# RWKV preparation split into two stages in neighbouring halves, with the set loads on ACT's queue

## The chip, the cores and the metric

The kernel runs on one core of a Trainium2 chip. The metric is the device time of one execution in microseconds, the median of several runs; lower is better. The core has five engines that each work through their own list of instructions in order and wait for one another by semaphores: PE (matrix products), DVE (vector), ACT (scalar functions and copies), POOL and SP. DMA transfers are issued from the queues of SP, ACT and POOL.

## The reference

The program computes two layers of one network on 512 latent and 256 context positions of width 2048. The first layer projects the normalised input and gives one half of the channels to a gated delta rule and the other half to an RWKV-7 recurrence, then projects back; the second layer has windowed attention and a wide convolution. The change touches the RWKV recurrence alone. It has 16 heads of 64 channels and runs once forward and once backward (d = 0, 1). In the reference it is one step per position:

```
sa = -einsum('bhvk,bhk->bhv', state, kk_t)
state = state * w_t + sa[..., None] * b_t + v_t[..., None] * k_t
o_t = einsum('bhvk,bhk->bhv', state, r_t)
```

## The kernel before

The heads are worked off as 8 pairs (a pair fills 128 partitions). A pair is cut in two halves, each of six chunks of 64 positions in either direction; the halves are numbered 0 to 15, and an even half is the first of its pair. Instead of 64 steps a chunk has a few 64 by 64 products, and for that each half needs a preparation: from the keys KA, BX, CX that SP loads, PE forms the products of a triangular matrix LT (`products`, L2086); the 16 by 16 diagonal blocks of it are inverted on DVE; and three rounds of products on PE merge them to the inverse TT of the 64 by 64 matrices (`turn_back` L2122, `left` L2134, `right` L2145, with DVE between them at L2378 and L2385). Five further groups of 48 or 16 small products on PE, BT, CT, LC, MB and MC (L2110), are copied by ACT (L2266) or masked by DVE (L2348).

The inversion of the blocks takes a way round over memory. ACT copies LT (L2257), SP and ACT store its blocks (L1061), SP loads them turned (L1069), DVE makes 30 small operations on them (15 steps, L1117 and L1119) and a last copy (L1081), SP stores the inverse (L1088) and loads it (L1095), and DVE spreads it to blocks of TT (L2353), which PE's first turn needs.

A scan over one half is a loop of six chunks. In each, PE forms W from the state (L2177), ACT copies the correction (L2283), PE forms SA (L2197), DVE copies it (L2410), PE forms the new state's share (L2202), and DVE updates the state (L2414). Between these stand three fills per chunk, so 18 slots per scan, in which all engines do the preparation of the next half: slot n runs `prepare(a, n)` for half a beside the scan of half a - 1. Constants say in which slot each step stands (`R_BT`, `R_STEPS`, `R_SPREAD`, `R_NEXT` and so on). Since the engines work in order, a step in a slot also holds up the recurrence behind it on its engine.

Three other things run in the slots. The output of a finished pair (`heads_out`) is done in the first scan of the next pair, on DVE in slots 0, 2, 4 and 9; its last part (L2438, L2440) raises `r_y`. DVE also adds up shares of a later product, 16 adds per scan (`later`, L2398), whose 256 KB operands POOL loads into four buffers (L2028); `LATER` says in which slots. And POOL loads the set of the next half (RX, KX, V, eg; `load_set`), while SP loads the gate rows bv and z of a pair (`load_rest`, L2041 and L2042) and the keys of the next half (`load_a`, L2036). SP's loop waits for `r_q`, the end of the groups that read the old keys, before it loads new ones:

```
for a in range(2 * PAIRS):
    if a + 1 < 2 * PAIRS:
        sp.wait_ge(S["r_q"], a * 6 + 6)
        load_a(a + 1)
    blocks_back(a)
    if a + 1 < 2 * PAIRS:
        blocks_there(a + 1)
    if a % 2 == 0 and a:
        load_rest(a // 2 - 1)
```

After the last scan's fill the delta rule's stage begins (`delta_start`); its loads follow the loop above on SP.

Of the kernel before, what the change touches and what calls it, by code (L numbers as in the profile page):

```python
# [28 lines left out]
PAIRS = 8  # L29
# [4 lines left out]
UN = 6  # L34
# [989 lines left out]
def column_tile(pe, e, done, lat, ready, each=None):  # L1024
# [19 lines left out]

STEPS = 15
LATE = 4
LATER = {0: 1, 3: 1, 6: 2, 7: 2, 8: 3, 9: 1, 10: 2, 13: 2, 16: 1, 17: 1}
R_STEPS = {1: range(0, 4), 2: range(4, 7), 3: range(7, 10), 4: range(10, 13), 5: range(13, 15)}
R_TURNED, R_DONE, R_SPREAD, R_NEXT = 1, 5, 9, 14
R_BT, R_CT, R_LC, R_MB, R_MC = 0, 1, 2, 6, 7  # L1050
R_TURN, R_LEFT, R_RIGHT = (10, 13, 16), (11, 14), (12, 15)
R_ORDER_OF = {name: n for n, name in enumerate(
    ("BT", "CT", "LC", "MB", "MC", "turn0", "left1", "right1", "turn1", "next", "left2", "right2", "turn2"))}

# [862 lines left out]
def phase_rwkv(nc, e):  # L1919
# [85 lines left out]
    def outs_by(m):  # L2005

        return m // 2 * 32 + (8 if m % 2 == 0 else 32)

    def states_by(m, j):

        return m // 2 * 13 + m % 2 * 6 + j + 1

    with nc.Block() as block:
        @block.gpsimd
        def _(pool):

            for n, name in enumerate(("r_y", "r_st")):
                pool.memset(unused[:, n:n + 1], 0.0).then_inc(S[name], 1)  # L2018
            for x in range(256):
                if x % 16 == LATE and x // 16 < 2 * PAIRS - 1:  # L2020
                    a = x // 16 + 1
                    if a >= 2:
                        pool.wait_ge(S["r_o"], outs_by(a - 2))
                        pool.wait_ge(S["r_s"], states_by(a - 2, UN))
                    load_set(pool, a, S["r_lp"])
                if x >= LATE:
                    pool.wait_ge(S["r_lu"], x - LATE + 1)
                pool.dma_start(late[:, x % LATE], io["w_ada"][8 + x // 16, :, x % 16]).then_inc(S[f"r_lw{x % LATE}"], 16)  # L2028

        @block.sync  # L2030
        def _(sp):
            def load_a(a, of=(0, 1, 2)):

                for q in of:
                    dst = (KA, BX, CX)[q]
                    sp.dma_start(dst[:].rearrange("p d u t -> p (d u t)"),  # L2036
                                 rk_d[a // 2, a % 2, q].rearrange("p d u t -> p (d u t)")).then_inc(S["r_la"], 16)

            def load_rest(i):
                sp.wait_ge(S["r_y"], 1 + i)  # L2040
                sp.dma_start(bv[:], rb_d[i]).then_inc(S["r_lb"], 16)  # L2041
                sp.dma_start(z[:], rz_d[i]).then_inc(S["r_lb"], 16)  # L2042

            def blocks_there(a):

                sp.wait_ge(S["r_pa"], a * 2 + 2)
                blocks_out(sp, e, S, "r", a, LT[a % 2], range(4))
                blocks_in(sp, e, S, "r", a, LBr, LB)

            def blocks_back(a):  # L2050

                inverse_out(sp, e, S, "r", a, ZBr, ZB)
                inverse_in(sp, e, S, "r", a, Z)

            load_a(0, (0, 1))
            sp.dma_start(bmask, io["base16"]).then_inc(S["r_b16"], 16)
            blocks_there(0)
            for a in range(2 * PAIRS):
                if a + 1 < 2 * PAIRS:
                    sp.wait_ge(S["r_q"], a * 6 + 6)  # L2060
                    load_a(a + 1)
                blocks_back(a)
                if a + 1 < 2 * PAIRS:
                    blocks_there(a + 1)
                if a % 2 == 0 and a:
                    load_rest(a // 2 - 1)
            load_rest(PAIRS - 1)
            delta_sync(sp)

        @block.tensor  # L2070
        def _(pe):
# [17 lines left out]
            def group(a, name):  # L2089


                hh, o = a % 2, bank(a, name)
                if name == "BT":
                    if a:
                        pe.wait_ge(S["r_t"], a * NT)
                    pe.wait_ge(S["r_pa"], a * 2 + 2)
                elif name == "CT":
                    if a:
                        pe.wait_ge(S["r_tt"], a * NT)
                elif name == "LC":  # L2100
                    pe.wait_ge(S["r_pe"], a * 2 + 1)
                elif name == "MB":
                    pe.wait_ge(S["r_pe"], a * 2 + 2)
                    set_there(pe, a)
                else:
                    pe.wait_ge(S["r_pd"], a * 3 + 1)
                left, right = {"BT": (BX, None), "CT": (CX, None), "LC": (CX, KA), "MB": (BX, RX[hh]), "MC": (CX, RX[hh])}[name]
                for d in range(2):
                    for u in range(NL[hh] if name in ("MB", "MC") else UN):
                        last = [pe.matmul(o[hs, d, u], left[hs, d, u], istk[hs] if right is None else right[hs, d, u],  # L2110
                                          start=True, stop=True) for hs in HEADS]
                done(last, "r_p" if right is None else "r_q")
# [13 lines left out]
            def left(a, l):  # L2126

                o = bank(a, f"left{l}")
                if l == 1:
                    pe.wait_ge(S["r_pd"], a * 3 + 3)  # L2130
                for d in range(2):
                    pe.wait_ge(S["r_tt"], a * NT + (l - 1) * 2 + d + 1)
                    for u in range(UN):
                        last = [pe.matmul(o[hs, d, u], LT[a % 2][hs, d, u], T[hs, d, u], start=True, stop=True) for hs in HEADS]  # L2134
                    done(last, "r_x")

            def right(a, l):

                o = bank(a, f"right{l}")
                if l == 2 and a + 1 < 2 * PAIRS:  # L2140
                    pe.wait_ge(S["r_pa"], (a + 1) * 2 + 2)
                for d in range(2):
                    pe.wait_ge(S["r_xs"], a * NX + (l - 1) * 2 + d + 1)
                    for u in range(UN):
                        last = [pe.matmul(o[hs, d, u, 0:32], TT[a % 2][hs, d, u], Xs[hs, d, u], start=True, stop=True) for hs in HEADS]  # L2145
                    done(last, "r_u")

            def prepare(a, n):


                for at, name in ((R_BT, "BT"), (R_CT, "CT"), (R_LC, "LC"), (R_MB, "MB"), (R_MC, "MC")):
                    if n == at:
                        group(a, name)
                if n == R_NEXT and a + 1 < 2 * PAIRS:
                    products(a + 1)
                if n in R_TURN:
                    turn_back(a, R_TURN.index(n))
                if n in R_LEFT:
                    left(a, R_LEFT.index(n) + 1)
                if n in R_RIGHT:  # L2160
                    right(a, R_RIGHT.index(n) + 1)
# [83 lines left out]
        def _(act):  # L2245
# [31 lines left out]
            def scan(i, hh, fill):  # L2277
                m = i * 2 + hh
                for j in range(UN):
                    act.wait_ge(S["r_w"], m * 12 + 2 * j + 2)  # L2280
                    if j:
                        act.wait_ge(S["r_sa"], m * 12 + 2 * j)
                    act.activation(W[:], W_, ACT.Copy, scale=-1.0).then_inc(S["r_wc"], 1)  # L2283
                    for n in range(3 * j, 3 * j + 3):
                        fill(n)

# [40 lines left out]
        def _(dve):  # L2327
# [26 lines left out]
                                  Z[:].rearrange("p d u j -> p (d u) j").unsqueeze(2).to_broadcast([P, 2 * UN, 4, 16]),  # L2354
                                  bmask[:, 8:12].unsqueeze(1).unsqueeze(3).to_broadcast([P, 2 * UN, 4, 16]), ALU.mult).then_inc(S["r_t"], 2)

            def prepare(a, n, first=False):

                if n == 0:
                    begin_blocks(dve, S, "r", a, ZB, first)  # L2360
                if n == R_TURNED:
                    blocks_turn(dve, S, "r", a, LBr, LB)
                for q, (at, name) in enumerate(((R_LC, "LC"), (R_MB, "MB"), (R_MC, "MC"))):
                    if n == at:
                        group(a, name, q)
                for k in R_STEPS.get(n, ()):
                    step_blocks(dve, S, "r", a, k, LB, ZB, tm)
                if n == R_DONE:
                    inverse_turn(dve, S, "r", a, ZBr, ZB)
                if n == R_SPREAD:  # L2370
                    spread(a)
                if n in R_LEFT:
                    l = R_LEFT.index(n) + 1
# [68 lines left out]
            def pair(i, more, first=False):  # L2442
                def fill0(n):
                    if n in OUT_DVE and not first:
                        heads_out(i - 1, OUT_DVE.index(n))
                    prepare(i * 2 + 1, n)

                def fill1(n):
                    if more:
                        prepare(i * 2 + 2, n)  # L2450
                    else:
                        delta_start(0, n)

# [4 lines left out]
                scan(i, 1, fill1)  # L2458

            for n in range(18):  # L2460
                prepare(0, n, True)
            pair(0, True, True)
            for i in range(1, PAIRS - 1):
                pair(i, True)
# [878 lines left out]
```

## Time and profile before

| what | us |
|---|---|
| median of 3 runs | 3698.22 (3694.42 to 3699.43) |
| the profiled execution | 3692.63 |
| its span, first to last instruction | 3690.8 |
| PE busy / DVE busy / ACT busy in the span | 3144.2 / 1990.8 / 1033.9 |
| mean granted clock of PE | 0.924 |

The profile is of one execution. A busy time is the sum over an engine's instructions; a wait is idle time of an engine before an instruction, put down to the one that ended it. Memory tiles have the names of the program's areas: `arena_r` is the working area of the RWKV stage, `tp` the banks in which PE puts the preparation's products, `xu` those of the recurrence, `pjl` and `pjc` those of the output.

### The profile page before, as it was taken

The page shows a single profiled execution, that of the slowest core. Times are in us where ns is not written, and L with a number is a line of the kernel's source. Part 1 is how long each engine was busy: PE and PEld are TensorE (multiplying, and loading weights), DVE is VectorE, ACT ScalarE, POOL GpSimd, SP SyncE. Part 2 cuts the span into 40 slices and gives each one's busy share as a digit, 9 for nine tenths or more (in the row PEclk, how much of TensorE's full clock was granted, in tenths as well). Part 3 has the DMA queues.
Part 4 walks back from the last instruction along what each step waited for, and adds up shares of the span by engine and source line. Part 5 has one row for each costly group of instructions (what it writes and reads, how often), then busy time and mean ns, then how long its engine had stood idle before and what let it go on. Part 6 is the DMA issues. An engine that isn't in the chain of part 4 may idle for free. (4 is left out here: it accounts for less than half of the span.)

```text
span 3690.8 us, 68228 instructions
## 1 busy us (share of the span) xinstructions
PE 3144.2 (85%) x28936; PEld 2597.5 (70%) x28936; DVE 1990.8 (54%) x3438; ACT 1033.9 (28%) x1649; POOL 736.6 (20%) x581
## 2 busy tenths in 40 slices
PE   8769999998999947666776778997997999998897
PEld 1158888886888846666666668886775777886484
DVE  2543555564555435555555656885103489887223
ACT  1313555453433311111111112322103433422202
POOL 0000000000000002122221200000664344465183
PEclk9879999998999978788887889998998999999998
DMA  9122434435454534444454534332623222221321
GB/s 393 58 67 66 150 119 142 134 116 166 150 185 157 157 120 152 133 152 144 131 155 139 165 95 150 118 93 75 217 86 120 75 80 82 79 85 64 113 95 72
DMA packets 263469, 465.88 MB, mean 126 GB/s; under 512 B 110480, under 2 KB 157040, under 8 KB 256800
## 3 DMA queue, kind: packets, MB, share of 16 engines
q1 hardware_dynamic: 217280, 365.12, 30.5%
q0 software_dynamic: 24336, 83.08, 6.9%
q10 hardware_dynamic: 21584, 13.77, 1.3%
q8 instruction: 208, 3.41, 0.4%
q14 instruction: 61, 0.50, 0.0%
HBM read 382.86 MB, written 81.63 MB: 126 GB/s over the span
## 5 line engine op out<-in xcount | busy, mean ns | idle before, releaser
L1038 PE MATMUL pjl<-high,w_high 128*128 128x512 f32 x816 | 328.3, 402 | 25.1 <-DVE low L2604 16.6
L1039 PE MATMUL pjl<-low,w_high 128*128 128x512 f32 x816 | 320.7, 393 | 0.0
L1040 PE MATMUL pjl<-high,w_low 128*128 128x512 f32 x816 | 320.3, 393 | 0.0
L2028 POOL DMA_DIRECT2D arena_r<-in_w_ada x256 | 138.7, 542 | 673.8 <-DVE arena_r L2398 617.2
L3034 DVE SCALAR_TENSOR_TENSOR arena<-arena,par 128x512 f32<-128x512 f32 x232 | 266.2, 1148 | 6.8
L1170 DVE TENSOR_TENSOR wl_in<-ring,wh_in 128x1024 fp32r<-128x1024 f32 x136 | 164.3, 1221 | 133.1 <-ACT wh_in L1163 133.1
L1021 POOL TENSOR_TENSOR w_low<-ring_o,w_high 128x1024 fp32r<-128x1024 f32 x88 | 221.8, 2520 | 6.9
L1151 PE MATMUL pjl<-h_high,wh_in 128*128 128x512 f32 x544 | 214.8, 395 | 9.2 <-DVE wl_in L1170 9.2
L2674 POOL TENSOR_TENSOR w_low<-ring_o,w_high 128x1024 fp32r<-128x1024 f32 x64 | 169.6, 2651 | 253.7 <-ACT w_high L2863 253.0
L2018 POOL MEMSET unused<- 128x1 f32 x2 | 0.1, 100 | 1102.7 <-POOLq L196 1102.7
L1151 PE MATMUL xu<-h_high,wh_in 128*128 128x512 f32 x544 | 220.2, 405 | 0.0
L1019 POOL TENSOR_TENSOR w_high<-ring_o,cst 128x1024 fp32r<-128x1024 f32 x88 | 172.2, 1956 | 235.9 <-PE pjl L1040 87.1
L1151 PE MATMUL xu<-h_high,wl_in 128*128 128x512 f32 x544 | 215.1, 395 | 0.0
L2122 PE MATMUL tp<-cst,arena_r 64*64 64x64 f32 x2304 | 96.4, 250 | 139.0 <-DVE arena_r L2353 137.2
L1151 PE MATMUL pjl<-h_high,wl_in 128*128 128x512 f32 x544 | 214.5, 394 | 0.0
L1151 PE MATMUL xu<-h_low,wh_in 128*128 128x512 f32 x544 | 213.9, 393 | 0.0
L1151 PE MATMUL pjl<-h_low,wh_in 128*128 128x512 f32 x544 | 213.5, 393 | 0.0
L2398 DVE SCALAR_TENSOR_TENSOR arena_r<-arena_r,csk 128x512 f32<-128x512 f32 x240 | 179.2, 747 | 61.0 <-DMA arena_r<-in_w_ada 53.4
L1038 PEld LDWEIGHTS pjl<-high,w_high 128*128 128x128 f32 x816 | 154.9, 190 | 70.2 <-issue 25.9
L2122 PEld LDWEIGHTS tp<-cst,arena_r 64*64 64x64 f32 x2304 | 90.9, 164 | 141.4 <-issue 141.4
L1040 PEld LDWEIGHTS pjl<-high,w_low 128*128 128x128 f32 x816 | 154.9, 190 | 33.4
L1039 PEld LDWEIGHTS pjl<-low,w_high 128*128 128x128 f32 x816 | 155.0, 190 | 32.5 <-issue 1.7
(469 smaller groups left out, 7359.0 us busy)
## 6 DMA issues: line engine op xcount, KB each, us to landing
ring<-in_w_lr SPq DMA_DIRECT2D x136, 512.0 KB, 4.1
arena_r<-in_w_ada POOLq DMA_DIRECT2D x256, 256.0 KB, 3.7
arena<-in_w_ada SPq DMA_DIRECT2D x32, 1024.0 KB, 11.7
ring_o<-in_w_out SPq DMA_DIRECT2D x64, 512.0 KB, 3.6
ring_o<-in_w SPq DMA_DIRECT2D x64, 512.0 KB, 3.5
arena_r<-rk_d SPq DMA_DIRECT2D x47, 384.0 KB, 4.5
rk_d<-arena_p SPq DMA_DIRECT2D x72, 192.0 KB, 1.9
arena_p<-gate_rows SPq DMA_DIRECT2D x32, 386.0 KB, 6.2
```

Of the source, the lines that this page charges most:

```text
L1019: pool.tensor_tensor(h, w, one, ALU.mult).then_inc(S[done + "h"], 1)
L1021: pool.tensor_tensor(l, w, h.bitcast(F32), ALU.subtract).then_inc(w_used, 1)
L1038: pe.matmul(lat, wh[:, c], ah, start=kk == 0, stop=False)
L1039: pe.matmul(lat, wh[:, c], al, start=False, stop=False)
L1040: last = pe.matmul(lat, wl[:, c], ah, start=False, stop=kk == KT - 1)
L1151: last = pe.matmul(lat, w[:, s, k], a[:, kk, 0:LAT], start=first, stop=final)
L1170: dve.tensor_tensor(e["wl"][:, n % RING], e["ring2"][:, n % 2], e["wh"][:, n % RING].bitcast(F32), ALU.subtract).then_inc(S["p_split"], 1)
L2028: pool.dma_start(late[:, x % LATE], io["w_ada"][8 + x // 16, :, x % 16]).then_inc(S[f"r_lw{x % LATE}"], 16)
L2122: last = [pe.matmul(o[hs, d, u], T[hs, d, u] if l else TT[a % 2][hs, d, u], istk[hs], start=True, stop=True) for hs in HEADS]
L2398: dve.scalar_tensor_tensor(a, late[:, k % LATE], c, a, ALU.mult, ALU.add).then_inc(S["r_lu"], 1)
L2674: pool.tensor_tensor(e["parts"][1][:, s % 2], ring[:, s].rearrange("p k c -> p (k c)"), e["parts"][0][:, s % 2].bitcast(F32), ALU.subtract ...
L3034: link(dve.scalar_tensor_tensor(ca[:], x[:, o:o + LAT], w[:, o:o + 1], ca[:], ALU.mult, ALU.add))
```

## The change

The preparation of a half is cut in two stages that lie in neighbouring scans. During the scan of half m, slots 0 to 12 hold the groups, the spread and the merging of half m + 1 and, in slot 8, the products of half m + 2; slots 12 to 17 hold the block inversion of half m + 2. Before, all of one half's preparation lay in one scan, with the inversion in slots 1 to 5, the spread in slot 9 and the next products in slot 14. The order of the groups and of the bank use, the slots of the late adds and the semaphores that PE waits for follow. SP now sends each half's inverse back as soon as it is there and before it waits for the next keys; its loading of the gate rows stands at the head of an even half's turn of the loop. The set of half m + 1 is issued by ACT, after its first copy of the correction in scan m, no longer by POOL. In scan 0 the first three slots also hold the inversion for half 1.

```diff
-LATER = {0: 1, 3: 1, 6: 2, 7: 2, 8: 3, 9: 1, 10: 2, 13: 2, 16: 1, 17: 1}
-R_STEPS = {1: range(0, 4), 2: range(4, 7), 3: range(7, 10), 4: range(10, 13), 5: range(13, 15)}
-R_TURNED, R_DONE, R_SPREAD, R_NEXT = 1, 5, 9, 14
-R_BT, R_CT, R_LC, R_MB, R_MC = 0, 1, 2, 6, 7
-R_TURN, R_LEFT, R_RIGHT = (10, 13, 16), (11, 14), (12, 15)
+LATER = {0: 1, 1: 2, 5: 2, 6: 1, 7: 2, 8: 2, 9: 2, 10: 1, 11: 1, 17: 2}
+R_STEPS = {12: range(0, 3), 13: range(3, 6), 14: range(6, 9), 15: range(9, 12), 16: range(12, 15)}
+R_BT, R_CT, R_LC, R_MB, R_MC, R_SPREAD, R_NEXT, R_TURNED, R_DONE = 0, 2, 1, 3, 4, 4, 8, 12, 17
+R_TURN, R_LEFT, R_RIGHT = (5, 9, 12), (6, 10), (7, 11)
...
-                if x % 16 == LATE and x // 16 < 2 * PAIRS - 1:
-                    a = x // 16 + 1
-                    if a >= 2:
-                        pool.wait_ge(S["r_o"], outs_by(a - 2))
-                        pool.wait_ge(S["r_s"], states_by(a - 2, UN))
-                    load_set(pool, a, S["r_lp"])
...
-            for a in range(2 * PAIRS):
-                if a + 1 < 2 * PAIRS:
-                    sp.wait_ge(S["r_q"], a * 6 + 6)
-                    load_a(a + 1)
+            blocks_back(0)
+            for a in range(1, 2 * PAIRS):
+                if a % 2 == 0:
+                    load_rest(a // 2 - 1)
+                sp.wait_ge(S["r_q"], a * 6)
+                load_a(a)
+                blocks_there(a)
                 blocks_back(a)
-                if a + 1 < 2 * PAIRS:
-                    blocks_there(a + 1)
-                if a % 2 == 0 and a:
-                    load_rest(a // 2 - 1)
...
                     act.activation(W[:], W_, ACT.Copy, scale=-1.0).then_inc(S["r_wc"], 1)
+                    if j == 0 and m + 1 < 2 * PAIRS:
+                        load_set(act, m + 1, S["r_lp"])
...
                 def fill0(n):
                     if n in OUT_DVE and not first:
                         heads_out(i - 1, OUT_DVE.index(n))
+                    if first and n < 3:
+                        for q in range(R_TURNED + 2 * n, R_TURNED + 2 * n + 2):
+                            blocks(1, q)
                     prepare(i * 2 + 1, n)
+                    if more:
+                        blocks(i * 2 + 2, n)
 
                 def fill1(n):
                     if more:
                         prepare(i * 2 + 2, n)
+                        blocks(i * 2 + 3, n)
```

The new `blocks(a, n)` on DVE holds what `prepare` held of the inversion: the memset and the turn in slot 12, three steps in each of slots 12 to 16, and the last copy in slot 17.

## Rows read from the trace of the kernel before

**Rows 1.** Stretches: scans 1, 2 to 13, and 14; PE, PEld, DVE, ACT, POOL busy, clock.
```profile
1423.10:1473.80 50.70, 36.52 (x984) 35.46 (x980) 27.65 (x80) 7.21 (x17) 10.74 (x20) 0.80 0.46 142
1473.80:2088.70 614.90, 421.70 (x11912) 408.69 (x11910) 348.95 (x956) 103.28 (x223) 130.60 (x240) 0.82 0.47 144
2088.70:2140.60 51.90, 34.60 (x873) 32.88 (x868) 31.95 (x79) 11.79 (x20) 8.62 (x16) 0.84 0.51 164
```

**Rows 2.** PE's waits in scans 2 to 13: total us, times, longest.
```profile
PE tp L2122 <- DVE arena_r L2353: 104.6, 12, 10.0
```

**Rows 3.** Timeline of scan 4, inversion to first turn: start, duration, engine, line.
```profile
1585.68 0.28 DVE L1081 COPY arena_r<-arena_r 48x256 f32<-48x256 f32 x1
...
1590.49 1.29 SPq L2036 DMA_DIRECT2D arena_r<-rk_d  x3
...
1591.83 0.95 SPq L1088 DMA_DIRECT2D zb_d<-arena_r  x2
...
1598.95 1.85 SPq L1095 DMA_DIRECT2D arena_r<-zb_d  x4
...
1603.46 0.96 DVE L2353 TENSOR_TENSOR arena_r<-arena_r 128x768 f32<-128x768 f32 x1 [1.67 <-DMA arena_r<-zb_d]
...
1604.56 0.69 PE L2122 MATMUL tp<-cst,arena_r 64*64 64x64 f32 x8 [8.92 <-DVE arena_r L2353]
```

**Rows 4.** Timeline, links of the recurrence: state to key product, correction to SA.
```profile
1593.84 0.28 DVE L2414 TENSOR_TENSOR arena_r<-xu,arena_r 128x128 f32<-128x128 f32 x1
1594.18 0.45 PE L2177 MATMUL xu<-arena_r 64*64 64x64 f32 x8 [1.90 <-DVE arena_r L2414]
...
1620.41 0.28 ACT L2283 ACTIVATE arena_r<-xu 128x128 f32<-128x128 f32 x1 [3.56 <-issue]
...
1620.74 0.45 PE L2197 MATMUL xu<-arena_r 64*64 64x64 f32 x8 [0.26 <-ACT arena_r L2283]
```

**Rows 5.** DVE's groups by form in scans 2 to 13: busy us, mean ns.
```profile
L2348 DVE TENSOR_TENSOR arena_r<-tp,arena_r 128x768 f32<-128x768 f32 x24 | 22.9, 955 | 25.2 <-PE tp L2110 25.2
```

**Rows 6.** Timeline of scan 4: a group at either clock, and two late adds.
```profile
1586.30 2.48 PE L2110 MATMUL tp<-arena_r 64*64 64x64 f32 x48
...
1588.86 1.56 PE L2110 MATMUL tp<-arena_r 64*64 64x64 f32 x48
...
1592.32 1.60 DVE L2398 SCALAR_TENSOR_TENSOR arena_r<-arena_r,csk 128x512 f32<-128x512 f32 x2
```

**Rows 7.** Timeline before scan 0: first and last of 30 block operations.
```profile
1338.13 0.18 DVE L1117 TENSOR_TENSOR arena_r<-arena_r 112x15 f32<-112x15 f32 x1
...
1345.88 0.17 DVE L1119 TENSOR_TENSOR arena_r<-arena_r 112x15 f32<-112x15 f32 x1
```

**Rows 8.** Timeline of scan 4: stores of LT's blocks on ACT, loads turned on SP.
```profile
1616.88 3.43 ACTq L1061 DMA_DIRECT2D lb_d<-arena_r  x4
...
1621.75 1.64 SPq L1069 DMA_DIRECT2D arena_r<-lb_d  x2
```

**Rows 9.** DMA issues of several stretches: count, KB each, median us to landing.
```profile
arena_r<-rk_d SPq DMA_DIRECT2D x1, 384.0 KB, 3.1
...
arena_r<-rk_d SPq DMA_DIRECT2D x1, 384.0 KB, 6.4
...
arena_r<-lb_d SPq DMA_DIRECT2D x24, 48.0 KB, 2.3
...
arena_r<-gate_rows SPq DMA_DIRECT2D x4, 256.0 KB, 9.5
...
arena_r<-re_d ACTq DMA_DIRECT2D x1, 6.0 KB, 11.8
...
arena_r<-re_d POOLq DMA_DIRECT2D x12, 6.0 KB, 5.5
```

**Rows 10.** Timeline of scan 4: the last part of a pair's output.
```profile
1600.26 0.74 DVE L2438 SCALAR_TENSOR_TENSOR arena_r<-pjl,arena_r 128x512 f32<-128x512 f32 x1
1601.04 0.75 DVE L2440 SCALAR_TENSOR_TENSOR arena_r<-arena_r 128x512 f32<-128x512 f32 x1
```

More of the change, by code:

```diff
@@ L1046 @@
 LATE = 4
-LATER = {0: 1, 3: 1, 6: 2, 7: 2, 8: 3, 9: 1, 10: 2, 13: 2, 16: 1, 17: 1}
-R_STEPS = {1: range(0, 4), 2: range(4, 7), 3: range(7, 10), 4: range(10, 13), 5: range(13, 15)}
-R_TURNED, R_DONE, R_SPREAD, R_NEXT = 1, 5, 9, 14
-R_BT, R_CT, R_LC, R_MB, R_MC = 0, 1, 2, 6, 7
-R_TURN, R_LEFT, R_RIGHT = (10, 13, 16), (11, 14), (12, 15)
+LATER = {0: 1, 1: 2, 5: 2, 6: 1, 7: 2, 8: 2, 9: 2, 10: 1, 11: 1, 17: 2}
+R_STEPS = {12: range(0, 3), 13: range(3, 6), 14: range(6, 9), 15: range(9, 12), 16: range(12, 15)}
+R_BT, R_CT, R_LC, R_MB, R_MC, R_SPREAD, R_NEXT, R_TURNED, R_DONE = 0, 2, 1, 3, 4, 4, 8, 12, 17
+R_TURN, R_LEFT, R_RIGHT = (5, 9, 12), (6, 10), (7, 11)
 R_ORDER_OF = {name: n for n, name in enumerate(
-    ("BT", "CT", "LC", "MB", "MC", "turn0", "left1", "right1", "turn1", "next", "left2", "right2", "turn2"))}
+    ("BT", "LC", "CT", "MB", "MC", "turn0", "left1", "right1", "next", "turn1", "left2", "right2", "turn2"))}
 def blocks_out(eng, e, S, q, a, LT, of):
@@ L2095, in group @@
                         pe.wait_ge(S["r_t"], a * NT)
-                    pe.wait_ge(S["r_pa"], a * 2 + 2)
-                elif name == "CT":
+                elif name == "LC":
                     if a:
                         pe.wait_ge(S["r_tt"], a * NT)
-                elif name == "LC":
+                    else:
+                        pe.wait_ge(S["r_pa"], 2)
+                elif name == "CT":
                     pe.wait_ge(S["r_pe"], a * 2 + 1)
                 elif name == "MB":
-                    pe.wait_ge(S["r_pe"], a * 2 + 2)
+                    pe.wait_ge(S["r_pd"], a * 3 + 1)
                     set_there(pe, a)
                 else:
-                    pe.wait_ge(S["r_pd"], a * 3 + 1)
+                    pe.wait_ge(S["r_pe"], a * 2 + 2)
                 left, right = {"BT": (BX, None), "CT": (CX, None), "LC": (CX, KA), "MB": (BX, RX[hh]), "MC": (CX, RX[hh])}[name]
@@ L2130, in left @@
                     pe.wait_ge(S["r_pd"], a * 3 + 3)
+                elif a + 1 < 2 * PAIRS:
+                    pe.wait_ge(S["r_pa"], (a + 1) * 2 + 2)
                 for d in range(2):
@@ L2139, in right @@
                 o = bank(a, f"right{l}")
-                if l == 2 and a + 1 < 2 * PAIRS:
-                    pe.wait_ge(S["r_pa"], (a + 1) * 2 + 2)
                 for d in range(2):
@@ L2148, in prepare @@
             def prepare(a, n):
-                for at, name in ((R_BT, "BT"), (R_CT, "CT"), (R_LC, "LC"), (R_MB, "MB"), (R_MC, "MC")):
+                for at, name in ((R_BT, "BT"), (R_LC, "LC"), (R_CT, "CT"), (R_MB, "MB"), (R_MC, "MC")):
                     if n == at:
@@ L2355, in spread, with blocks @@
                                   bmask[:, 8:12].unsqueeze(1).unsqueeze(3).to_broadcast([P, 2 * UN, 4, 16]), ALU.mult).then_inc(S["r_t"], 2)
-            def prepare(a, n, first=False):
-                if n == 0:
-                    begin_blocks(dve, S, "r", a, ZB, first)
+            def blocks(a, n):
                 if n == R_TURNED:
+                    begin_blocks(dve, S, "r", a, ZB, a == 0)
                     blocks_turn(dve, S, "r", a, LBr, LB)
-                for q, (at, name) in enumerate(((R_LC, "LC"), (R_MB, "MB"), (R_MC, "MC"))):
-                    if n == at:
-                        group(a, name, q)
                 for k in R_STEPS.get(n, ()):
@@ L2369, in prepare @@
                     inverse_turn(dve, S, "r", a, ZBr, ZB)
+            def prepare(a, n):
+                for q, (at, name) in enumerate(((R_LC, "LC"), (R_MB, "MB"), (R_MC, "MC"))):
+                    if n == at:
+                        group(a, name, q)
                 if n == R_SPREAD:
@@ L2460, in _ @@
             for n in range(18):
-                prepare(0, n, True)
+                blocks(0, n)
+            for n in range(18):
+                prepare(0, n)
             pair(0, True, True)
```

## The prediction

> **What bounds the kernel now.** I read the table of stretches first, cut where each scan's first state update (L2414) starts. The RWKV stage is one of several stages run in turn; scans 2 to 13 take 614.9 us, that is 51.2 each or 102.5 per pair, and in them PE is busy 69% and DVE 57% of the time [rows 1]. No engine is full, so the order of waits decides. The list of PE's waits is next: 104.6 us in 12 waits, 8.7 per half, of the first turn (L2122) for DVE's spread (L2353) [rows 2]. The timeline says what the spread waits for [rows 3]: DVE ends the block inversion at 1585.96, but SP stands before MC's wait and issues three key loads first, at 1590.49; the inverse goes out at 1591.83, behind those loads, and has landed only at 1598.95; the way back lands just before the spread at 1603.46. That is 17.5 us from inversion to spread, and PE idles for the last 8.9 of them. All engines work in order, so the recurrence, queued behind the turn on PE, stands too.
>
> The recurrence itself is short: state to key product 0.34, correction to SA 0.33 [rows 4], with four more links of about that size. What fills a half is what stands in its 18 slots. So I walk the new slots with the durations of the old ones, t counted from the half's first key product (L2177).
>
> **Prices.** A 48-matmul group 1.56, 2.48 at the lower granted clock; two adds of the late shares 1.60 [rows 6], so one about 0.8; a full mask 0.96 [rows 5]; the spread 0.96 [rows 3]; the 30 block operations 7.0 (first to last 7.92, less the one mask that stands between them) [rows 7]. Memset, turn, the small copies and state updates are 0.1 to 0.3 each.
>
> **The odd half** (no output work; MB and MC have 16 matmuls).
> - Chunk 0: on PE the key product and the state's and output's sets of eight 1.2 (eight of a group's 48 are 0.26), BT 1.4 to the next issue, SA 0.24, LC 1.56 to its end: 4.4. DVE then masks LC, 0.96, and makes two adds, 1.6, before it may update the state; 0.34 later the next key product: 7.3.
> - Chunk 1: again 1.2, then MB and MC, 0.5 each, with SA between; DVE masks both in 0.4 each and reaches the spread 3.0 after the key product (t 10.2). Spread 0.96, the turn that waits for it 1.4, then the key product queued behind the turn on PE: 5.7.
> - Chunk 2: 1.2, left 1.4, its second mask at 3.2 and one add on DVE, then SA's copy at 4.1; right, its second sum at 4.7; two adds to 6.3; state update and key product: 6.6 (t 19.6). PE is done with right at 17.5 and has made the products (slot 8) by 19.1.
> - Chunk 3: ACT has copied LT at 19.7 and then issues four DMAs, 3.4 [rows 8], ahead of its next correction, which so starts at 23.1 (the trace shows the same stand of 3.56 [rows 4]). SA 23.5, its copy 24.0; the second turn's copies on ACT to 24.2, left 1.4 after them, masks, one add, state update at 27.1; right lies under it to 27.8: 8.4, t 28.0.
> - Chunks 4 and 5: 1.1 until DVE is through, memset and turn 0.65, blocks 7.0, four small operations 1.1: 37.9. DVE's queue alone sets these; the recurrence lies under it.
> - Then the end copy, two adds and the new pair's memset before the next key product: 2.3, so 40.2. Thirteen late adds now stand in slots 5 to 11 with four buffers; I add 1 (0 to 3) for their loads. Sum 41, against 51.2.
>
> Three covers hold this. The hop: DVE wants the spread at 10.2, and the inverse leaves at about 0.4 with nothing ahead of it on SP; it took 11.6 from issue to spread behind 1.15 MB [rows 3], so even that costs 1.7. The turned blocks: LT out and in took 6.5 to the end of the second issue plus 2.3 for the landing, at most 8.8 [rows 8, 9], from 19.7, wanted at 29.5. The set: issued behind the first correction, wanted by MB at 8.3.
>
> **The set's move to ACT.** On POOL the issue hid nobody; on ACT it stands between W's copy and BT's copy. The trace has no such issue inside a scan; four small DMAs cost ACT 3.4 while SP issued too [rows 8]. BT's copy is wanted 2.0 after W's copy ends, so 1.4 is uncovered at the most, and CT waits for it with slack of that size. I take 0 (0 to 1.5 per half). The Trainium skill (DMA: Bandwidth & Descriptors, "Issuing engines are not separate DMA queues") says that another issuing engine saves only the time to initiate, usually small beside the transfer. By it the move gains nothing here. The row of 3.4 us is not small; by it the move can only cost, and the sum would be up to 22 us higher over 15 halves.
>
> **The even half.** Here the change of SP's order has a price. Before an even half a, SP now waits in the loading of gate rows for r_y of pair a/2-2; only then may it load the keys of a. DVE gives that r_y in the output's last part, in slot 9 of scan a-2 (L2438, L2440) [rows 10]. But PE wants those keys for the products in slot 8 of the same scan. No deadlock, since DVE reaches slot 9 without PE, but PE stands.
> - Chunk 0 6.9; chunk 1 9.4 (full masks, output work of 1.6, MB 1.1 later for its set); left and right follow, and PE stands before the products at 21.5.
> - DVE ends the state update at 22.4, two adds 24.0, output 0.74 and 0.75 with a step between, r_y at 25.8.
> - Then two gate-row loads and three key loads on one queue. Of three key loads the first landed 3.1 after its issue, the third 6.4 after its own, 7.3 after the first [rows 9]: 2.1 per 384 KB. 512 KB ahead add 2.8, so 10.1 (8 to 11.5): 36.0. PE idles 14.5.
> - Products at the lower clock 2.5: 38.5; LT 0.5 and ACT's issues 3.4: 42.5; correction to the next key product 5.0 as in the odd half: 47.5; then 1.1, 0.65, 7.0, 1.1 and 0.3 as above: 57.5. Late adds hide in the stand.
> So even halves get slower, 57.5 against about 52, and odd ones faster. A pair: 98.5 against 102.5, 4 less, with bounds 4 either side (landing 2, late loads and ACT's issue 2).
>
> **The rest.** Scans 2 to 13: 6 pairs, 24 less. Scan 1: 41 for 50.7 [rows 1], 10 less. Scan 0 has no output and no wait, but the next half's blocks stand in its first three slots and their hop is open: about 49 by the same walk for the 51 of an average scan, 2 less. Scan 14 has neither blocks nor products: 38 for 51.9 [rows 1], 14 less; but the delta stage's loads are issued at its slot 9 and its row loads took 9.5 from issue [rows 9], which now leaves a wait of about 2 in scan 15: 12 less. Before scan 0, the products' DMA issues on ACT now stand before the second turn and not the third: 1 more. Sum 24 + 10 + 2 + 12 - 1 = 47 less (15 to 85).
>
> The profiled execution took 3692.6 us, span 3690.8, 1.9 outside it. 3692.6 less 47 is 3645.6; the median of the runs, 3698.2, lies 5.6 above the profiled one, so 3651.
>
> **Rivals.**
> 1. *The wait on r_y is met in time.* Then six even halves lose 14.5 and the low clock's 0.9 each, 92 in all: 3559. For it: the loading of gate rows waited for r_y before, too, and PE's largest wait in scans 2 to 13 is another [rows 2]. Against: there it stood at the end of SP's turn, a whole scan after the output; now slot 9 has to come before slot 8, and the output's last part does end late in the scan's third chunk [rows 10]. 0.08.
> 2. *The set is late.* On ACT's queue at the stage's start the set's last part landed 11.8 after its issue [rows 9]. If it does so in each scan, beside the hop on SP's queue and the late loads, MB starts at 14.5, not 8.3, in 15 halves: 6.2 each, 93 more, 3744. It decides from 3.1 per half on, a landing later than 11.4 after the first key product. Against: at that start two sets, the keys and the late loads were issued at once; inside the scans, from POOL, the same part lands 5.5 after its issue [rows 9]. 0.14.
> 3. *The change doesn't do what it says*: the spread still waits, since the hop is long in both kinds of half. By the 11.6 of rows 3 it is 1.7 in eight odd halves, 13 in all: 3664; if DVE comes to it 3 earlier as well, 3688. 0.08.
> 4. My forecast: 0.70.
>
> **How the numbers follow.** My own range is 3615 to 3685, from the bounds of the pair and the rest. Rival 3 lies in or just above it, rivals 1 and 2 outside; to leave no more than 2 in 10 out I take 3600 to 3694. About 0.2%, 7.4 us, is what a measurement of this kernel tells from no change. Slower by more is rival 2 alone, 0.14; within it falls the end of rival 3 and the top of mine, 0.08; faster 0.78.
>
> **What would show it.** In the profile after: PE's wait of L2122 for the spread gone or under 2 each; in its place six waits of the products (L2086) of 10 to 17 us for key loads, with SP's loads of gate rows waiting for the output (L2440); scans alternating at about 41 and 57; SP's inverse out within 0.5 of the end copy; ACT's set issue just behind the first correction of each scan. No such wait of the products means rival 1; a wait of MB's group (L2110) for the set means rival 2. Odd halves over 46 would break the walk itself.

## The result and the profile after

The changed kernel takes 3669.45 us, the median of five runs (3664.38 to 3678.24), against 3698.22 for the kernel before, timed beside it: ratio 0.9919 [0.9904, 0.9934]. It is 29 us faster; 47 were forecast, and 3669 lies in the range. The profiled execution has a span of 3667.0 us, 23.8 less than before.

The table of stretches of the kernel after, cut as in [rows 1]: scan 1, scans 2 to 13, scan 14; columns PE, PEld, DVE, ACT and POOL busy, clock, DMA share, GB/s.

```profile
1408.80:1451.70 42.90, 32.65 (x992) 31.14 (x992) 27.21 (x79) 6.33 (x16) 9.11 (x17) 0.96 0.56 162
1451.70:2059.30 607.60, 421.06 (x11904) 406.16 (x11904) 343.83 (x954) 100.28 (x222) 102.93 (x192) 0.85 0.50 145
2059.30:2102.90 43.60, 34.01 (x944) 32.78 (x944) 23.51 (x49) 9.46 (x19) 8.05 (x15) 0.88 0.61 197
```

Scan 1 lost 7.8 of 50.7 and scan 14 8.3 of 51.9 as these windows cut them, but scans 2 to 13, twelve of the sixteen, went only from 614.9 to 607.6. (The rows before are cut at state updates, these at first key products. Cut at key products in both, scan 0 went from 51.1 to 43.5, scan 1 from 51.1 to 42.9, scans 2 to 13 from 614.8 to 607.6, scan 14 from 48.1 to 43.6, scan 15 from 40.3 to 41.5. Those lengths are used below.)

PE's and DVE's waits in scans 2 to 13 of the kernel after (total us, times, longest):

```profile
PE tp L2078 <- DMA arena_r<-rk_d: 85.9, 6, 15.5
...
PE tp L2115 <- DVE arena_r L2348: 20.4, 12, 2.8
...
DVE arena_r L2396 <- DMA arena_r<-in_w_ada: 14.7, 17, 2.5
...
DVE arena_r L1074 <- DMA arena_r<-lb_d: 7.9, 6, 2.1
PE tp L2103 <- DMA arena_r<-re_d: 7.0, 8, 1.3
```

The wait of [rows 2], 104.6 us of the first turn for the spread, is down to 20.4 (L2115 is the turn now, L2348 the spread). In its place PE stands before the products (L2078) for the keys, six times, 14.3 each (a stand, below). SP's queue in the same stretch says who held the keys back:

```profile
SPq L2034 <- DVE arena_r L2438: 158.3, 6, 27.4
...
SPq L1094 <- DMA zb_d<-arena_r: 18.6, 12, 3.2
```

SP waits six times for the output's last part (L2438) in front of the gate rows (L2034). Behind that the keys are queued. The inverse's way over memory is short now: SP's wait for its store is 18.6, and in the same twelve scans of the kernel before it was 67.5:

```profile
SPq L1095 <- DMA zb_d<-arena_r: 67.5, 12, 6.2
```

The timeline of scan 6, which begins at 1654.11, shows one such stand (start, duration, engine, line); the rows that answer are [rows 9, 10]:

```profile
1681.92 0.75 DVE L2438 SCALAR_TENSOR_TENSOR arena_r<-arena_r 128x512 f32<-128x512 f32 x1
...
1682.70 0.35 SPq L2034 DMA_DIRECT2D arena_r<-rb_d  x1
1683.10 0.43 SPq L2035 DMA_DIRECT2D arena_r<-rz_d  x1
1683.58 1.62 SPq L2029 DMA_DIRECT2D arena_r<-rk_d  x3
...
1692.91 2.40 PE L2078 MATMUL tp<-arena_r 64*64 64x64 f32 x40 [14.13 <-DMA arena_r<-rk_d]
...
1696.33 1.84 ACTq L1060 DMA_DIRECT2D lb_d<-arena_r  x4
```

The output ends at 1682.67, 0.03 later SP issues the gate rows, then the keys, and 10.2 after the output PE makes the products, at the lower clock (2.40 for 40 of 48 matmuls).

The odd scan behind it, 1711.80 to 1755.2, has no stand. The way of the inverse there, which answers to [rows 3]:

```profile
1711.66 0.27 DVE L1080 COPY arena_r<-arena_r 48x256 f32<-48x256 f32 x1
...
1711.96 1.02 SPq L1087 DMA_DIRECT2D zb_d<-arena_r  x2
...
1715.12 2.20 SPq L1094 DMA_DIRECT2D arena_r<-zb_d  x4
```

From the last copy to the issue of the way back it takes 3.5, where [rows 3] have 13.3. So the change does what it says in the odd halves and gives it back in the even ones: scans alternate at 42.5 (odd, mean of six) and 58.7 (even), where before they were 50.4 and 52.1.

### The profile page after: what moved, and what is told of

The parts are those of the page before. It is cut to its first block and busy times, and to the rows that moved or that the text cites. A ratio compares the mean times of both kernels' runs of the same rounds, so it can differ in the third digit from the quotient of the medians.

```text
span 3667.0 us, 68206 instructions
## 1 busy us (share of the span) xinstructions
PE 3142.9 (86%) x28936; PEld 2593.9 (71%) x28936; DVE 1985.0 (54%) x3438; ACT 1030.0 (28%) x1649; POOL 701.9 (19%) x521
## 5 line engine op out<-in xcount | busy, mean ns | idle before, releaser
L1038 PEld LDWEIGHTS pjl<-high,w_high 128*128 128x128 f32 x816 | 154.9, 190 | 70.5 <-issue 26.0
L1162 ACT ACTIVATE wh_in<-ring 128x1024 fp32r<-128x1024 f32 x136 | 142.5, 1054 | 108.0 <-DMA ring<-in_w_lr 64.5
L1777 DVE SCALAR_TENSOR_TENSOR arena_p<-arena_p,par 128x772 f32<-128x772 f32 (+1 forms) x96 | 89.5, 933 | 118.3 <-ACT arena_p L1562 115.8
```

The lines of the kernel that those rows point to most:

```text
L1038: pe.matmul(lat, wh[:, c], ah, start=kk == 0, stop=False)
L1162: act.activation(e["wh"][:, n % RING], e["ring2"][:, n % 2], ACT.Copy).then_inc(S["p_hi"], 1)
```

## The experiments

The experiments ran in two groups, e1 to e4 and e5 to e8, each beside the kernel before again. Its medians were 3702.51 and 3701.62 there, for 3698.22 beside the changed kernel. So medians of different groups can lie some 4 us apart for that alone, and small differences are given by the ratios too.

**e1: the gate rows behind the keys.** The theory at this point: the six stands are the cost of one queue order, SP's wait for the output in front of the keys, and nothing else in the split needs them. The rival: PE stands there for another reason, or the stand moves to the next wait.

```diff
             for a in range(1, 2 * PAIRS):
-                if a % 2 == 0:
-                    load_rest(a // 2 - 1)
                 sp.wait_ge(S["r_q"], a * 6)
                 load_a(a)
                 blocks_there(a)
+                if a % 2 == 0:
+                    load_rest(a // 2 - 1)
                 blocks_back(a)
```

> The changed kernel with one thing moved: SP loads an even half's keys first and the gate rows behind the blocks' way out and in. My theory: the six waits of the products for keys (85.9 us in all) stand for SP's wait on the output; they go, even scans fall from 58.7 to 43 (41 to 46), odd ones stay at 42 to 43, and the run is 3575 to 3592. Rival: those waits hide others (the turned blocks, the late loads, DVE's queue) that come last next; then even scans stay at 50 or more and the run is over 3625.

Measured: 3589.51 us, ratio to the kernel before 0.9692 [0.9674, 0.9711]. That is 80 us below the changed kernel (84 by the ratios) for two lines moved. The stretch of scans 2 to 13:

```profile
1456.20:1983.70 527.50, 414.92 (x11906) 398.20 (x11906) 342.79 (x955) 99.67 (x222) 103.24 (x192) 0.90 0.57 167
```

80.1 us less than the changed kernel's 607.6, so the gain lies there: even scans fell to 45.5, odd ones stayed at 42.5. The timeline of scan 6 (from 1633.8):

```profile
1648.85 1.30 SPq L2029 DMA_DIRECT2D arena_r<-rk_d  x3
...
1658.36 1.60 PE L2078 MATMUL tp<-arena_r 64*64 64x64 f32 x48
...
1661.69 0.75 DVE L2438 SCALAR_TENSOR_TENSOR arena_r<-arena_r 128x512 f32<-128x512 f32 x1
...
1668.08 0.42 SPq L2034 DMA_DIRECT2D arena_r<-rb_d  x1
```

The keys are issued 12.8 before the output's last part begins; in the changed kernel they came 0.9 behind its end. PE does not stand before the products, which run at full clock (1.60 for 48), and the gate rows find the output ended long ago. The theory holds. What waits next is DVE for the turned blocks:

```profile
DVE arena_r L1074 <- DMA arena_r<-lb_d: 24.1, 11, 3.6
```

2.2 each in the same scans, against 7.9 in 6 in the changed kernel.

**e2: the old kernel with SP's order alone.** How much of the gain is the split in two stages, and how much the new order on SP's queue? The kernel before, with the inverse sent back ahead of the next keys; its slots are left as they were.

```diff
             for a in range(2 * PAIRS):
+                blocks_back(a)
                 if a + 1 < 2 * PAIRS:
                     sp.wait_ge(S["r_q"], a * 6 + 6)
                     load_a(a + 1)
-                blocks_back(a)
-                if a + 1 < 2 * PAIRS:
                     blocks_there(a + 1)
```

> The kernel before with SP's order alone changed: the inverse goes out and comes in before SP waits for MC and loads the next keys. My theory: the hop falls from 17 us to about 7, but DVE reaches the spread in slot 9 behind its adds, as in scan 14 of the kernel before, which had no keys to load and took 48.1 for 51.4; so 2 to 5 us per half in 15 halves, 3625 to 3668. Rival A: PE's 8.7 us per half go whole, 3570 or below. Rival B: the hop was not what the spread waited for, 3690 to 3706.

Measured: 3662.77 us, 0.9895 [0.9878, 0.9912]. Its waits in scans 2 to 13, to be read beside [rows 2]:

```profile
PE tp L2121 <- DVE arena_r L2352: 70.5, 12, 7.2
...
SPq L1095 <- DMA zb_d<-arena_r: 16.3, 12, 2.4
```

The turn's wait for the spread fell from 104.6 to 70.5, and SP's for the store of the inverse from 67.5 to 16.3. The time lies in the theory's range. It confirms the reading of [rows 3]: the keys ahead of the inverse on SP's queue cost the hop its time. The order alone is worth as much as the whole change, whose interval overlaps with this one. The split, with the set's move, is worth what lies between this run and e1, some 73 us, but only once SP's order lets it.

**e3 and e4: the set.** Does the set's move to ACT cost anything? In e3 the changed kernel loads it on POOL again, at the old place in POOL's loop; e4 is the kernel before with this move alone.

```diff
 e3
             for x in range(256):
+                if x % 16 == LATE and x // 16 < 2 * PAIRS - 1:
+                    ...
+                    load_set(pool, a, S["r_lp"])
...
                     act.activation(W[:], W_, ACT.Copy, scale=-1.0).then_inc(S["r_wc"], 1)
-                    if j == 0 and m + 1 < 2 * PAIRS:
-                        load_set(act, m + 1, S["r_lp"])
```

> The changed kernel with the set's loads back on POOL's queue at the place they had. My theory: the move to ACT cost 0 to 1.5 us per half, so 3647 to 3675. Rival A: the set on ACT's queue is what keeps the halves over the forecast (late for MB, in ACT's way): below 3645. Rival B: MB now stands so early that only ACT's queue brings the set in time: MB waits for the set on POOL 3 us or more per half, over 3690.

> The kernel before with the set's loads alone moved to ACT, behind the first correction of each scan. My theory: nothing to gain, 0 to 1.5 us per half to lose, 3695 to 3722. Rival: the move itself is a gain (POOL's late loads are not held up by the set), below 3685.

Measured: e3 3680.64, 0.9941 [0.9926, 0.9956]; e4 3705.38, 1.0007 [0.9997, 1.0017]. In the kernel before the move is worth nothing, as expected. e3 missed its range: it lies above the theory's 3675 and short of rival B's 3690. In the changed kernel the move shows no net cost, and if anything a gain: without it the time is 11 us longer (8 by the ratios), though the two intervals overlap. Scan 0 starts at 1371.7 in e3 and at 1365.2 in the changed kernel (between 1365.2 and 1367.1 in all six kernels here with the set on ACT), odd halves are 1.9 longer and even ones 0.9 shorter. Their waits for the set in the stretch 1440 to 2080, first e3:

```profile
PE tp L2109 <- DMA arena_r<-re_d: 10.8, 7, 2.5
```

and the changed kernel:

```profile
PE tp L2103 <- DMA arena_r<-re_d: 7.8, 9, 1.3
```

Neither row is large. The issue of the four loads on ACT took 2.0 us of that engine in scan 6 (1654.88 to 1656.92), and it hid: ACT's copy of BT, which came behind it at 1658.29, still had to wait 0.69 for PE.

**e5: the wait alone.** The stand has two terms: the wait for the output, and 512 KB of gate rows ahead of the keys. This kernel keeps the wait and moves the gate rows behind the keys.

```diff
-            def load_rest(i):
-                sp.wait_ge(S["r_y"], 1 + i)
+            def load_rest(i, wait=True):
+                if wait:
+                    sp.wait_ge(S["r_y"], 1 + i)
...
                 if a % 2 == 0:
-                    load_rest(a // 2 - 1)
+                    sp.wait_ge(S["r_y"], a // 2)
                 sp.wait_ge(S["r_q"], a * 6)
                 load_a(a)
+                if a % 2 == 0:
+                    load_rest(a // 2 - 1, False)
```

> The changed kernel, in which SP still waits for the output's last part before it loads an even half's keys, but issues the two loads of gate rows behind the keys and not ahead of them. Theory (PE's stand is the late r_y, at 28.6 us after the half's first key product in the changed kernel, plus a hop of 10.2 from there to the products, of which the 512 KB of gate rows ahead on the queue were put at 2.8): the hop is 7.4, the six stands shrink from 15.5 to about 12.7, and the time is some 17 below the changed kernel's 3669, 3652 (3645 to 3662). Rival A (the gate rows ahead cost the keys nothing, the wait for r_y is all of it): stands of 15.5 and 3669 (3664 to 3674). Rival B (the stand came from the gate rows' loads alone and not from the wait): the stands go, about 3590.

Measured: 3657.27, 0.9882 [0.9862, 0.9903]. PE's wait before the products and the timeline of one, in scan 6 of this kernel (L2081 is the line of the products, L2441 that of the output):

```profile
PE tp L2081 <- DMA arena_r<-rk_d: 70.6, 6, 12.3
```
```profile
1680.27 0.75 DVE L2441 SCALAR_TENSOR_TENSOR arena_r<-arena_r 128x512 f32<-128x512 f32 x1
1681.05 1.30 SPq L2029 DMA_DIRECT2D arena_r<-rk_d  x3
...
1689.28 2.83 PE L2081 MATMUL tp<-arena_r 64*64 64x64 f32 x48 [12.14 <-DMA arena_r<-rk_d]
```

The stand fell by (85.9 - 70.6) / 6 = 2.6 per even half, even halves are 3.0 shorter, and the time is 12 below the changed kernel (14 by the ratios), in the theory's range. The hop from the output to the products is 7.7 in the mean of six (8.3 in the scan shown) for 10.2. The estimate of 2.8 for the 512 KB was right; the rest of the stand, 11.8, comes from the wait, with the keys' own way of 7.7 behind it.

**e6: the output one slot earlier.** A dose for the wait: the output's last part on DVE in slot 8, ahead of two late adds.

```diff
-                    if n in OUT_DVE and not first:
-                        heads_out(i - 1, OUT_DVE.index(n))
+                    if n in (0, 2, 4, 8) and not first:
+                        heads_out(i - 1, (0, 2, 4, 8).index(n))
```

> The changed kernel with the output's last part on DVE in slot 8 in place of slot 9, so ahead of two late adds of 0.8 each; nothing else is moved. Theory (the stand hangs on r_y one for one): r_y comes about 1.6 earlier, the products come about 1.6 earlier in six even halves, the stand falls from 15.5 to about 14, and the time is 10 below 3669: 3659 (3655 to 3664). Rival A (the output's products on PE, in slot 7, are only ready then, so the last part waits for PE): r_y no earlier, 3669 (3665 to 3673). Rival B (the two adds now behind it hold up the recurrence that PE needs before the products): the same or slower, 3669 to 3676.

Measured: 3662.69, 0.9888 [0.9867, 0.9909].

```profile
PE tp L2078 <- DMA arena_r<-rk_d: 78.3, 6, 14.0
```

The output ends 26.5 after the half's first key product in the mean of six, for 28.9 in the changed kernel, and the products start at 37.2 for 39.2: 2.0 earlier, where 1.6 were expected. The stands are 1.3 shorter each and even halves 2.1, the time is 7 less (11 by the ratios). As in theory, though by the times alone (intervals overlap) it could not be told from no change; the row and the starts tell it. Odd halves, which this edit leaves as they were, are 1.3 longer than in the changed kernel: means of six halves from one execution can differ by that much without a cause that I know.

**e7: e1 with the set on POOL.** The edit of e3 made on e1, to see whether its price belongs to the stand.

> The kernel of e1_rows_after_keys (3589.5) with the loads of the set put back on POOL's queue, behind the late loads, as before the change. Theory from e3 (on POOL the set lands later than on ACT: 6.5 lay before scan 0, and MB's group waited for it in odd halves, chunk 1 there 8.7 for 7.6): 6.5 and 7 times 1.1 slower, 3603 (3597 to 3612), with a wait of MB's group for the set of 2 to 3 in odd halves. Rival (the difference in e3 came with the stand, which leaves POOL's late loads in another order): the same as e1, 3586 to 3594.

Measured: 3594.80, 0.9712 [0.9696, 0.9728], against 0.9692 for e1: 5 to 7 us longer, less than the 7.5 that the theory had at the least, and just above the rival. PE's wait for the set is 10.8 in 7 times, as in e3, and not the 2 to 3 per odd half of the theory. Odd halves are 2.3 longer than in e1 and even ones 1.4 shorter; scan 0 starts at 1370.3 for 1365.4. These are the same signs as in e3, so they do not belong to the stand, but in neither pair do the intervals part, and e6 has odd halves 1.3 longer without any such edit. e3 and e7 lean together to a gain of some 5 to 11 us from the set on ACT in the split kernel; it is not shown, and its size stays open.

**e8: ACT's stores behind the correction.** The walk put the four stores of LT's blocks on ACT, 3.4 us, on the path of each half's fourth chunk. Here, on e1, they stand behind the correction: `products` with `False` makes the copies of LT alone, and `stores` the four issues.

```diff
...
                 if n == R_NEXT and a + 1 < 2 * PAIRS:
-                    products(a + 1)
+                    products(a + 1, False)
+                if n == R_NEXT + 1 and a + 1 < 2 * PAIRS:
+                    stores(a + 1)
                 if n in R_TURN:
```

> The kernel of e1_rows_after_keys (3589.5) with ACT's four stores of the blocks of LT one slot later, behind the correction of the scan's fourth chunk instead of ahead of it; the turn's copies on ACT stay behind the stores. The prediction's walk (the stores' 3.4 lie on the path of the fourth chunk): the chunk falls from 7.0 or 7.2 by about 3 in 14 halves, 42 less, 3548 (3540 to 3560). Rival (the turn's copies, which the next products on PE wait for, still stand behind the same stores, so the chunk's later half sets its end): SA comes 3 earlier, the state update no more than 0.5 earlier, 3582 to 3592.

Measured: 3585.93, 0.9688 [0.9668, 0.9707], the same as e1 within the intervals. The timeline of scan 6:

```profile
1664.72 0.28 ACT L2283 ACTIVATE arena_r<-xu 128x128 f32<-128x128 f32 x1
1664.78 2.74 ACTq L1060 DMA_DIRECT2D lb_d<-arena_r  x4
1667.57 0.33 ACT L2275 ACTIVATE arena_r<-tp 128x192 f32<-128x192 f32 x1 [2.56 <-PE tp L2115]
```

The correction (L2283) now comes ahead of the stores, but the turn's copies (L2275) still come behind them, and PE's next product of the merging waits for these ahead of the recurrence. The fourth chunk stayed at 7.1 and 7.3 in the mean for 7.2 and 7.0 in e1. (The trace puts ACT's 2.56 before the copy down to PE's turn; in them ACT was issuing.) The rival holds: the stores stood ahead of two things that the chunk's end needs, and moving them past one frees nothing.

The best versions are thus e1 and e8, 3.1% below the kernel before; no run tells the two apart.

## Why the prediction was right, and where it was too large

**The stand: right in place, cause and size.** Six waits of the products for the keys were forecast at 14.5 each, 10 to 17; they are 14.3 in the mean, 15.5 at the most. The hop from the output to the products was put at 10.1 and measured 10.2 in the mean of six. e1 takes the stand away by its cause, e5 takes the share of the gate rows away by its estimated size, and e6 moves it with the output. Rival 1 was the kernel without that stand; e1 is it, and it is 80 us faster than the changed kernel, where the rival had 92.

**The walk of the even half: mis-sized.** Forecast 57.5, measured 58.7. Two errors partly cancel, so that it came so close is in part luck. The output was to end at 25.8 and ended at 28.9; from the products on 21.5 were forecast and 19.5 came. The first: chunks 0 and 1 take 19.5 together for 16.3. I had priced every group there at 1.56, the full clock. But in scan 6 the clock granted in chunk 0 was 0.68, a mix of the two levels, 2.4 and 1.2 GHz (in scans 2 and 12 it was 0.79 and 0.81), and 1.00 in scan 7. These windows are the last chunk of scan 5 and chunk 0 of scan 6, then the last chunk of scan 6 and chunk 0 of scan 7, then the same two of scans 8 and 9, of the changed kernel:

```profile
1647.70:1654.11 6.41, 2.53 (x72) 2.26 (x72) 5.74 (x25) 0.28 (x1) 0.54 (x1) 0.93 0.07 18
1654.11:1663.56 9.45, 8.52 (x193) 8.38 (x193) 4.87 (x10) 3.00 (x4) 1.61 (x3) 0.68 0.79 221
...
1707.27:1711.80 4.53, 2.53 (x72) 2.26 (x73) 3.98 (x21) 0.28 (x1) 0.00 (x0) 1.00 0.23 61
1711.80:1719.02 7.22, 6.52 (x217) 6.38 (x217) 4.81 (x9) 1.90 (x3) 2.13 (x4) 1.00 0.74 246
...
1812.34:1816.87 4.53, 2.53 (x72) 2.25 (x72) 3.98 (x21) 0.28 (x1) 0.00 (x0) 1.00 0.01 4
1816.87:1825.63 8.76, 8.06 (x216) 7.92 (x216) 4.80 (x9) 1.90 (x3) 2.14 (x4) 0.81 0.77 221
```

Ahead of the pair's start PE was busy 2.53 of 6.41 us (the new pair's memset and two late adds stand there, too), ahead of the odd half 2.53 of 4.53. But scan 9 was granted 0.81 behind the same 2.53 of 4.53, so what PE did in the chunk ahead does not alone decide; what does stays open. The groups in chunk 0 of scan 6:

```profile
1655.45 2.77 PE L2103 MATMUL tp<-cst,arena_r 64*64 64x64 f32 x48
...
1658.43 2.32 PE L2103 MATMUL tp<-arena_r 64*64 64x64 f32 x48
```

against 1.57 each in scan 7: 2.0 in this chunk alone. The same chunk of the kernel before ran at 1.00:

```profile
1671.94:1677.59 5.65, 5.65 (x193) 5.65 (x195) 5.10 (x18) 3.33 (x5) 3.20 (x6) 1.00 0.85 280
```

What the clock cost can be read from these windows. In each of the six even scans chunk 0 is as long as PE is busy in it plus 0.93 or 0.94, and for the 192 or 193 matmuls that took PE 5.65 in the kernel before it is now busy 7.24 to 8.52, at 0.68 to 0.81. That is 2.2 in the mean, where chunk 0 is 1.9 over the walk. Chunk 1 goes the same way; these are scans 8 and 10, and at 1.00 it takes 9.6, near the 9.4 of the walk:

```profile
1763.54:1776.06 12.52, 8.96 (x192) 8.74 (x194) 6.53 (x11) 3.71 (x7) 1.61 (x3) 0.73 0.21 58
...
1868.35:1877.94 9.59, 6.21 (x193) 5.94 (x195) 6.53 (x11) 3.57 (x6) 1.07 (x2) 1.00 0.20 58
```

The even halves of e1, which have no stand, are 45.5 where the walk without its stand and its slow products gives 57.5 - 14.5 - 0.9 = 42.1: 3.4 too short there too, so this error is the walk's and not the stand's. That the clock makes up most of it was read and not tested by a run of its own. The second: behind the stand ACT's four stores took 1.84 in scan 6 and 2.3 in the mean of the six, not the 3.4 of [rows 8], and e8 shows that the fourth chunk does not hang on their place ahead of the correction. That is about half of the 2.0; the rest was not traced.

**The odd half: mis-sized by 1.5.** Forecast 41, measured 42.5. Chunk 1 took 7.6 for 5.7. In scan 9, where the clock was 1.00 and the set was there in time, it took the 5.7 of the walk, and in scan 11 at 0.82 it took 9.3 (1.9 of it a pause of PE for which the trace names no cause):

```profile
1825.63:1831.34 5.71, 4.88 (x152) 4.64 (x154) 3.52 (x7) 0.77 (x2) 1.07 (x2) 1.00 0.61 168
...
1923.68:1933.01 9.33, 6.46 (x152) 6.22 (x154) 3.62 (x7) 0.77 (x2) 1.07 (x2) 0.82 0.62 147
```

Three of the six stood at 0.79 to 0.82, and in four MB's group waited 0.3 to 1.3 for the set. (The first turn's wait for DVE, 20.4 in twelve, is 0.6 to 1.0 in each odd half and 2.3 to 2.8 in each even one.) The late adds waited 2.2 per odd half for their loads (13.3 of the 14.7 in the twelve scans), where 1 was put in. Chunk 2 was 0.9 over, chunk 3 1.1 under.

**The pairs.** So a pair is 101.3, not 98.5, and six pairs give 7 where 24 were forecast. Each half was right to within 4%; but the gain of a pair is the small difference between their sum and the old pair's 102.5, and 1.2 on the one half and 1.5 on the other took two thirds of it. This is the step that failed: groups of chunks 0 and 1 priced at the full clock, late loads priced too low.

**The rest.** Scans 0 and 1 gave 16 where 12 were forecast (7.6 and 8.2). Scans 14 and 15 together gave 3 where 12 were forecast: scan 14 is a pair's first half too, and its chunk 1 took 11.4; I had walked it at 38 and it took 43.6. I had also held that walk, from key product to key product, against the 51.9 of [rows 1], which is cut at state updates; cut alike, the old scan 14 took 48.1, so 3.8 of the 12 were never there. Scan 15 got 1.2 longer where a wait of 2 for row loads was put in, but no engine's list of waits there has one for them. The stretch before scan 0 got 1.6 shorter, not 1 longer, and what follows the last state update 4 longer. The sum is 7 + 16 + 3 + 2 - 4 = 24, the difference of the two spans. The 4 has no cause that I could name: over all the kernels run that stretch lies between 1517 and 1523.

**The set.** Its move was put at 0, with a cost of up to 22. Rival 2, the set late, is out: MB's group waits 1.3 at the most, and it would have decided from 3.1 on. The set's last part lands 7.7 after its issue on ACT (median of twelve), not 11.8. The Trainium skill (DMA: Bandwidth & Descriptors, "Issuing engines are not separate DMA queues") has another issuing engine save no more than the time to initiate. In the kernel before the runs agree: e4 is 1.0007. In the split kernel they lean to a gain of 5 to 11 us; no run shows the net cost that I read out of the row of 3.4.

**Rival 3,** a spread that still waits: the turn's wait of 1.7 per half in the changed kernel is of that size, but the hop is not its cause: among DVE's waits in scans 2 to 13 there is none for the inverse's load, and in scan 7 the spread (1724.39) follows at once on MC's mask (1724.05, 0.42 long). And e1, in which the same wait is 19.9, is 80 faster all the same.

## What to carry to other kernels

Read the list of an engine that issues loads as a chain: a wait in front of a load that nobody needs yet holds back every load behind it, and one move on SP's list was worth 80 us in the new schedule (e1) and another 40 in the old one (e2), where the rebuilt schedule as it stood gave 29. So time a new order on the queues and a new placement in the slots each by itself. And where a gain is the small difference of two long walks, give each price that the old trace shows only in another setting (here a group's time at the full clock) its own bounds.

## What the runs showed of the hardware that was not expected

The time that an issue holds its engine was no constant of the transfer: the same four stores of 12 KB on ACT took 3.43 us in scan 4 before the change [rows 8], 1.84 in scan 6 of the changed kernel and 2.74 in scan 6 of e8. It varies as much within one kernel: 1.90 to 3.43 over scans 2 to 13 before, 1.84 to 3.27 after. And chunk 0 of scan 6 was granted 1.00 before the change and 0.68 after it, with as many matmuls: in the chunk ahead of it PE had been busy 5.21 of 5.84 us before, and 2.53 of 6.41 after. That goes together and is not shown to be the cause, since 2.53 of 4.53 came ahead of 1.00 in scan 7 and of 0.81 in scan 9.
